# LayerNorm 1 by tiles of 516, 344 and 172 tokens, the last block by 392, 344, 184 and 112, and halves of 516 read as 256 and 260 columns

### What does this kernel compute?

```python
def block_out(x, o_attn, c, w_out, ln1_g, ln1_b, w_up, w_down, ln2_g, ln2_b):
    mixed = jnp.concatenate([o_attn, c], axis=-1)              # 2048 channels
    z = jnp.einsum('nte,ed->ntd', mixed, w_out)                # 2048 x 2048
    h = layer_norm(DN_ALPHA * x + z, ln1_g, ln1_b)
    f = jnp.einsum('ntf,fd->ntd', jnp.square(jax.nn.relu(jnp.einsum('ntd,df->ntf', h, w_up))), w_down)
    return layer_norm(DN_ALPHA * h + f, ln2_g, ln2_b)          # w_up 2048 x 8192
```

### What was edited?

- LayerNorm 1 works on tiles `LT` of 516, 344 and 172 tokens. The 344 and 172 tiles are computed side by side, the latter four channel tiles behind, each in a single bank out of six. Normalization steps are drained by two instead of four in the output projection; tile 1's statistics follow step 17, tile 2's come after the second tile of `up0`.
- The last block's tiles `TL` are 392, 344, 184 and 112 tokens; the 344 tile straddles the halves, so `up7` computes it as 124 + 220 columns.
- A half is read as 256 and 260 columns, and written to columns 256 to 771 of a pair of banks, so that other engines see it as one contiguous run. The rows of `oA`, `cB` and the sums `h_*` are 520 elements apart instead of 516. `up0`, `Ux` and the first tile of `out` use it.

```diff
-TL = [(0, 516), (516, 264), (780, 144), (924, 108)]
+ROW = 520
+LT = [(0, 516), (516, 344), (860, 172)]
+TL = [(0, 392), (392, 344), (736, 184), (920, 112)]

+def xr_order():
+    order = [(0, dc) for dc in range(16)]
+    for st in range(20):
+        order += [(t, dc) for t, dc in ((1, st), (2, st - 4)) if 0 <= dc < 16]
+    return order

 # back_order()
-    for t in range(2):
-        for dc in range(16):
-            steps.append(("out", t, dc))
-            xr_load()
-            if t == 1:
-                if dc in (1, 3, 5):
-                    steps.append(("wp", dc // 2))
-                if dc == 13:
-                    steps.append(("wp", 3))
-                if dc == 0:
-                    steps.append(("stat", 0))
-                    todo += norm_order(0)
-                else:
-                    drain(4)
-    drain(99)
+    for dc in range(16):
+        steps.append(("out", 0, dc))
+        xr_load()
+    for st in range(20):
+        for t, dc in ((1, st), (2, st - 4)):
+            if 0 <= dc < 16:
+                steps.append(("out", t, dc))
+                xr_load()
+                if t == 2 and dc in (1, 3, 5, 13):
+                    steps.append(("wp", (1, 3, 5, 13).index(dc)))
+        if st == 0:
+            steps.append(("stat", 0))
+            todo += norm_order(0)
+        elif st == 17:
+            drain(99)
+            steps.append(("stat", 1))
+            todo += norm_order(1)
+        else:
+            drain(2)
     steps.append(("hsave", 0))
     for t in range(2):
         for i in range(8):
             ...
             steps.append(("up0", fc, t))
             if t == 0:
-                if i == 0:
-                    steps.append(("stat", 1))
-                    todo += norm_order(1)
-                drain(6)
+                if i == 1:
+                    drain(99)
+                    steps.append(("stat", 2))
+                    todo += norm_order(2)
+                drain(4)

 # back_banks(): ("out", 0), up0 and ("stat", 0) take pairs (2 * (i % 3), 2)
-        wide = s[0] in ("out", "up0") or (s[0] in ("up7", "dn7") and s[2] == 0)
-        if wide or s[0] == "stat" or s == ("statL", 0):
+        if s[0] == "up0" or s == ("stat", 0) or s[:2] == ("out", 0):
             bank[s] = (2 * (i % 3), 2)
             i += 1
-        elif s[0] in ("up7", "dn7"):
+        elif s[0] in ("out", "up7", "dn7"):
             bank[s] = (j % 6, 1)
             j += 1

-    xTP_d = din("xTP", [2, 16, 128, HALF])
+    xTP_d = din("xTP", [16, 128, NT])

 # two(bank): what the other engines read of a pair of banks
-        return psum[:, bank:bank + 2, 0:n // 2]
+        return psum[:, bank * 512 + 256:bank * 512 + 256 + HALF]

 # wide(bank, terms, event)
-                for a in range(2):
-                    mm = pe.h.matmul(banks[bank + a][:, 0:HALF // 2], w, x[:, a * (HALF // 2):(a + 1) * (HALF // 2)],
-                                     start=(i == 0), stop=(i == n - 1))
+                pe.h.matmul(banks[bank][:, 256:512], w, x[:, 0:256], start=(i == 0), stop=(i == n - 1))
+                mm = pe.h.matmul(banks[bank + 1][:, 0:HALF - 256], w, x[:, 256:HALF], start=(i == 0), stop=(i == n - 1))

 # up7
+                n0, n = TL[t]
+                for f in range(2):
+                    x0, x1 = max(n0, f * HALF), min(n0 + n, (f + 1) * HALF)
+                    if x0 < x1:
+                        mm = narrow(banks[b][:, x0 - n0:x1 - n0],
+                                    [(w[:, (1, 0, 3, 2)[2 * f2 + c // 8], c % 8, :],
+                                      (oA if c < 8 else cB)[f][:, c % 8, x0 - f * HALF:x1 - f * HALF]) for c in range(16)])
```

More of the change, by code:

```diff
@@ L156 @@
 N_RING = WSTEP[("up7", 7, 0)]
+def xr_order():
[3 more added lines that the diff above has]
+    return order
+XRL = xr_order()
 def norm_order(t):
@@ L174, in xr_load @@
     def xr_load():
-        if xr_next[0] < 32:
+        if xr_next[0] < len(XRL):
             steps.append(("xr", xr_next[0]))
@@ L396, in at @@
         return nc.alloc_sbuf_tensor_at(name, list(shape), dt, offset=off).ap()
-    XC = region(33024)
+    XC = region(33280)
     XO = region(34048)
@@ L404, in _build @@
     TMP = region(11392)
-    SM = region(8000)
+    SM = region(7744)
     assert cur[0] <= nc.sbuf_top, (cur[0], nc.sbuf_top)
@@ L430, in _build @@
     eps_c = small("eps_c", [128, 1], F32, 4)
-    assert so[0] <= SM + 8000, so[0] - SM
-    psum = nc.alloc_psum_tensor("psum", [128, 8, 512], F32).ap()
-    banks = [psum[:, i, :] for i in range(8)]
+    assert so[0] <= SM + 7744, so[0] - SM
+    psum = nc.alloc_psum_tensor("psum", [128, 8 * 512], F32).ap()
+    banks = [psum[:, i * 512:(i + 1) * 512] for i in range(8)]
     slots = at("slots", SL, [128, 6, 16, 128], BF16)
@@ L452, in _build @@
     QT = at("QT", XC, [128, 8, NT], BF16)
-    cB = [at("cB%d" % i, XC + 16512 + i * 8256, [128, 8, HALF], BF16) for i in range(2)]
-    kv_off = [XO + 16512, XO + 24768, CV + 25152, SL, SL + 8224]
+    cB = [at("cB%d" % i, XC + 16640 + i * 8320, [128, 8, ROW], BF16) for i in range(2)]
+    kv_off = [XO + 16640, XO + 24896, CV + 25152, SL, SL + 8224]
     kc = [at("kc%d" % i, o, [128, 2048], BF16) for i, o in enumerate(kv_off)]
@@ L463, in _build @@
     ao_s = at("ao_s", TMP + 10240, [8, 512], BF16)
-    oA = [at("oA%d" % i, XO + i * 8256, [128, 8, HALF], BF16) for i in range(2)]
+    oA = [at("oA%d" % i, XO + i * 8320, [128, 8, ROW], BF16) for i in range(2)]
     wo_off = [SL + i * 4096 for i in range(6)] + [CV + 8768 + i * 4096 for i in range(4)] \
-        + [XO + 16512 + (i // 2) * 8256 + (i % 2) * 4096 for i in range(4)] + [XC + i * 4096 for i in range(2)]
+        + [XO + 16640 + (i // 2) * 8320 + (i % 2) * 4096 for i in range(4)] + [XC + i * 4096 for i in range(2)]
     wo = [at("wo%d" % i, o, [128, 2048], BF16) for i, o in enumerate(wo_off)]
@@ L471, in _build @@
     acc = at("acc", KTO, [128, 16, NT], F32)
-    ones2 = at("ones2", XO + 32992, [128, 128], F32)
+    ones2 = at("ones2", XO + 33152, [128, 128], F32)
     tmp = [at("tmp%d" % i, TMP + i * 2080, [128, HALF], F32) for i in range(5)]
-    ln1 = [[at("ln1_%s%d" % (x, t), XC + 8192 + (2 * t + i) * 2080, [128, HALF], F32) for i, x in enumerate("SQ")]
+    ln1 = [[at("ln1_%s%d" % (x, t), XC + 8320 + (0, 4160, 6912)[t] + i * (2080, 1376, 704)[t], [128, LT[t][1]], F32)
+            for i, x in enumerate("SQ")] for t in range(3)]
+    ln2 = [[at("ln2_%s%d" % (x, t), SM + (2 * t + i) * 1568, [128, 392], F32) for i, x in enumerate("SQ")]
            for t in range(2)]
-    ln2 = [[at("ln2_%s%d" % (x, t), SM + t * 4160 + i * (2080, 1056)[t], [128, (HALF, 264)[t]], F32)
-            for i, x in enumerate("SQ")] for t in range(2)]
-    h_sum = {x: at("h_" + x, o, [128, 8, HALF], BF16) for x, o in (("TA", XC), ("TD", XC + 8256), ("TE", XO + 16512))}
+    h_sum = {x: at("h_" + x, o, [128, 8, ROW], BF16) for x, o in (("TA", XC), ("TD", XC + 8320), ("TE", XO + 16640))}
     H = {"B11": oA[0], "B12": oA[1], "TB": oA[1], "B21": cB[0], "TC": cB[0], "B22": cB[1], **h_sum}
@@ L484, in _build @@
     raw = [at("raw%d" % i, o, [128, 4, 1024], BF16)
-           for i, o in enumerate((CV + 17024, XO + 24768, SL + 8192, SL + 16384))]
-    last_w = [at("last_w%d" % i, o, [128, 4, 1024], BF16) for i, o in enumerate((XC, XC + 8256, XO + 16512, CV + 512))]
+           for i, o in enumerate((CV + 17024, XO + 24960, SL + 8192, SL + 16384))]
+    last_w = [at("last_w%d" % i, o, [128, 4, 1024], BF16) for i, o in enumerate((XC, XC + 8320, XO + 16640, CV + 512))]
     X52 = [at("X52_%d" % i, o, [128, 2, 1024], BF16) for i, o in enumerate((CV + 29344, SL))]
@@ L650, in xr_load @@
         if k >= 5:
-            sp.wait_ge("acc", "out", (k - 5) // 16, (k - 5) % 16)
-        sp.h.dma_start(out=xr[k % 5], in_=xTP_d[k // 16, k % 16]).then_inc(*M.up16("xr%d" % (k % 5), k))
+            sp.wait_ge("acc", "out", *XRL[k - 5])
+        t, dc = XRL[k]
+        t0, n = LT[t]
+        sp.h.dma_start(out=xr[k % 5][:, :n], in_=xTP_d[dc][:, t0:t0 + n]).then_inc(*M.up16("xr%d" % (k % 5), k))
     def sp_att(sp):
@@ L1150, in _build @@
     BB = back_banks(BACK)
-    SQ1 = [(t, dc) for t in range(2) for dc in range(1, 16)]
+    SQ1 = [(t, dc) for t, dc in XRL if dc > 0]
     SQ2 = [s[1:] for s in BACK if s[0] == "dn7" and s[1] > 0]
@@ L1183, in x_before, with two @@
         return U_STEPS[k - 2] if k >= 2 else None
-    def two(bank, n=HALF):
-        return psum[:, bank:bank + 2, 0:n // 2]
-    def as_two(ap):
-        return ap.rearrange("p (a n) -> p a n", a=2)
+    def two(bank):
+        return psum[:, bank * 512 + 256:bank * 512 + 256 + HALF]
     def out_of(step):
         b, nb = BB[step]
-        if nb == 2:
-            return two(b), as_two
-        return ps(b, TL[step[2]][1]), lambda ap: ap
+        return two(b) if nb == 2 else ps(b, (LT if step[0] == "out" else TL)[step[1] if step[0] == "out" else step[2]][1])
     def temp_of(b, p, q):
@@ L1211, in stats_of @@
         if kind == "stat":
```

(77 more changed lines are left out.)

56 lines of the change are left out of this document (26 added, 30 removed).

### What does the profiler show before the change?

The page is one execution under the profiler, slowest core; times in us unless marked ns, Lnnn a source line. Parts: engine busy times, 40 slices in busy tenths (PEclk is TensorE's granted clock), DMA queues, the critical chain, the costliest instruction groups (busy, mean ns, idle before and its releaser), DMA issues.

```text
span 1612.7 us, 32250 instructions; the slowest of 8 cores (1604.5 to 1612.7 us)
## 1 busy us (share of the span) xinstructions
PE 1526.4 (95%) x12348; PEld 1153.5 (72%) x12348; DVE 936.8 (58%) x1291; ACT 512.8 (32%) x1029; POOL 326.7 (20%) x295
## 2 busy tenths in 40 slices
PE   4899999999979999899999999999999999999986
PEld 2466556887647688778677687786776877768876
DVE  0499999899646535662454544444444444441874
ACT  0011222432767612353023041150330411303566
POOL 2010000000021123402042140240421503200432
PEclk9999999999989999999999999999999999999988
DMA  9785774356399863525444746547447444682122
GB/s 131 117 143 101 149 150 118 96 119 116 65 156 166 160 140 88 130 53 105 79 79 79 131 80 105 105 83 127 79 82 128 80 82 77 136 153 53 47 90 78
DMA packets 78454, 171.72 MB, mean 106 GB/s; under 512 B 25264, under 2 KB 53328, under 8 KB 69088
## 3 DMA queue, kind: packets, MB, share of 16 engines
q0 software_dynamic: 38288, 114.53, 43.1%
q1 hardware_dynamic: 40016, 55.12, 13.3%
HBM read 260.78 MB, written 40.17 MB: 187 GB/s over the span
## 4 chain that ended last, share of the span: by engine, by line
PE 85%; DMA 6%; ACT 3%; issue 2%; DVE 2%; POOL 1%; DVEq 0%; ACTq 0%; POOLq 0%; SPq 0%
PE psum L1318 31%; PE psum L1397 24%; PE psum L675 23%; PE psum L1330 3%; DMA slots<-winP 3%; DMA vc<-cvP 3%; DVE acc L1597 1%; ACT cB L870 1%; DMA v<-vscr 1%; ACT acc L1547 1%; PE psum L1434 1%; PE psum L767 1%; PE psum L806 0%; POOL ln_Q L1228 0%; PE psum L773 0%
## 5 line engine op out<-in xcount | busy, mean ns | idle before, releaser
L1397 PE MATMUL psum<-hid,raw 128*128 128x344 bf16 x2688 | 393.3, 309 | 1.6 <-ACT hid L1517 1.6
L1397 PEld LDWEIGHTS psum<-hid,raw 128*128 128x128 bf16 x2688 | 262.9, 98 | 130.4 <-issue 1.9
L1005 DVE SCALAR_TENSOR_TENSOR cacc<-u_ext,pch_s,cacc 128x1062 f32<-128x1062 bf16 x210 | 264.4, 1314 | 1.0
L675 PE MATMUL psum<-xo_s,slots 128*128 128x344 bf16 (+2 forms) x1440 | 217.0, 313 | 5.5 <-DMA slots<-winP 5.5
L1683 DVE TENSOR_TENSOR acc<-psum,acc 128x344 f32<-128x344 f32 x240 | 123.9, 516 | 152.7 <-PE psum L1397 152.7
L675 PEld LDWEIGHTS psum<-xo_s,slots 128*128 128x128 bf16 x1440 | 141.4, 98 | 80.8 <-issue 6.2
L1506 ACT COPY tmp<-psum 128x516 f32<-128x516 f32 x72 | 42.0, 584 | 378.9 <-PE psum L1318 378.9
L1228 POOL TENSOR_TENSOR ln_Q<-ln_Q,tmp 128x516 f32<-128x516 f32 (+3 forms) x90 | 89.7, 996 | 183.7 <-ACT tmp L1541 99.3
L1266 POOL TENSOR_TENSOR raw<-raw 128x2048 bf16<-128x2048 bf16 x24 | 97.7, 4070 | 144.1 <-DVE X L1627 144.1
L525 POOL DMA_DIRECT2D slots<-winP x38 | 20.3, 546 | 386.6 <-PE psum L675 352.5
L1318 PE MATMUL psum<-oA,raw 128*128 128x258 bf16 x768 | 93.6, 273 | 3.3 <-ACT tmp L1497 3.2
(11 more groups left out here) (175 smaller groups left out, 2257.0 us busy)
## 6 DMA issues: line engine op xcount, KB each, us to landing
raw<-wupP POOLq DMA_DIRECT2D x32, 1024.0 KB, 8.3
raw<-wdnP POOLq DMA_DIRECT2D x28, 1024.0 KB, 8.2
slots<-winP POOLq DMA_DIRECT2D x38, 512.0 KB, 10.5
xr<-xTP SPq DMA_DIRECT2D x32, 258.0 KB, 3.6
wo<-woutP POOLq DMA_DIRECT2D x16, 512.0 KB, 21.8
ks<-ck SPq DMA_DIRECT2D x8, 1020.0 KB, 9.5
vs<-cv SPq DMA_DIRECT2D x8, 1020.0 KB, 13.4
xo_s<-xo POOLq DMA_DIRECT2D x8, 532.0 KB, 24.9
```

What stands on the lines that cost most here:

```text
L675: mm = pe.h.matmul(out, l, r, start=(i == 0), stop=(i == n - 1))
L1005: dve.h.scalar_tensor_tensor(out=o, in0=i_, scalar=pch[:, ch, j:j + 1], in1=o, op0=ALU.mult, op1=ALU.add).then_inc(*M.up("tap", ch, j))
L1397: mm = pe.h.matmul(ps(b, n), w[:, (1, 0, 3, 2)[2 * h2 + f2], j % 2, p, :], hid[(4 * blk + p) % 5][:, f2, t0:t0 + n], start=(k == 0), stop= ...
```

### How long did it take before?

| what | value |
|---|---|
| median of 3 runs | 1618.88 us (1618.77 to 1794.68) |
| the profiled execution's own time | 1613.79 us |
| its span, slowest core | 1612.7 us (cores 1604.5 to 1612.7) |
| granted TensorE clock, mean of the cores | 0.981 to 0.986 |
| TensorE busy | 1526.4 us (95%), 12,348 matmuls |
| VectorE, ScalarE, GpSimd busy | 58%, 32%, 20% |
| chain that ended last | PE 85%, DMA 6%, ACT 3%, issue 2%, DVE 2% |
| output projection | about 570 to 689 us of the span |
| up block 0, then blocks 1 to 6 | 689 to 752, then to 1452 us |
| last block with LayerNorm 2 | 1452 to 1613 us |

### Faster or slower?

The edit saved 0.82% of the run time.

| | before | after |
|---|---|---|
| median | 1618.88 us (3 runs, 1618.77 to 1619.10) | 1605.89 us (4 runs, 1602.36 to 1608.30) |
| ratio | | 0.9918, 95% interval 0.9894 to 0.9942 |
| the profiled execution's own time | 1613.79 us | 1602.36 us |
| span, slowest core | 1612.7 us | 1601.1 us |
| granted clock, cores | 0.981 to 0.986 | 0.984 to 0.987 |

A forecast was written before the change was run, and what follows sets the result against it. The prediction took TensorE, 95% busy, to bound the kernel. Its terms, 6 + 1.5 + 7 + 3 + 2 = 19.5 us off 1618.9, gave 1599.5 us, range 1591 to 1611 us.

The forecast's parts named there:

- A pair of 256 and 260 columns takes 220.2 to 221.8 ns instead of 223.8, 6 us in all: Output projection, first up block and 24 seven-product steps: 2,112 pairs of matmuls get shorter, 4 to 8 us off, 6 taken.
- The last block's matmuls give 1.5 us, its waits 2: Last block: fewer matmuls of half-filled width, 1.5 us; a shorter wait for tile 1's sum, 2 us net.
- Two norm steps at a time over six single banks remove the waits of the output projection, 7 us: Output projection: TensorE's 6.7 us of waits and the lower clock after the longest would mostly go, 7 us off.
- Only 172 tokens are left in the first up block, 3 us go: First up block: normalization of the second half held TensorE 3.2 us; with 172 tokens left, 3 us go.
- Nothing changes ahead of the output projection: Stages up to the end of attention: the prediction gave them no term in its sum.
- the rivals: Whole kernel: about 1625 us if 260 columns cost as much as 264 and small instructions put VectorE or GpSimd behind.
- the chances of the forecast: Whole kernel: faster by over 2% 0.04, within 2% 0.94, slower by over 2% 0.02.

### Why the forecast of 1599.5 us was near, and what was wrong in it

The kernel after took 1605.9 us, 13.0 less than the 1618.9 before; 1599.5, or 19.5 less, was forecast with a range of 1591 to 1611 (1618.9 less 19.5 is 1599.4). Behind attention the profiled execution gained 15.5 us. The outcome has two main causes: a half of the tokens costs TensorE 3.7 ns less per pair of matmuls, and the last block has fewer and shorter waits. Each was shown alone: with the halves alone the kernel took 1608.1 against 1616.5 us, 8.4 us off (ratio 0.9948, 0.9900 to 0.9997), and with the last block's tiles and banks alone that block took 151.7 instead of 159.9 us. LayerNorm 1 by three tiles, alone, gave 2.9 us by the medians (ratio 0.9975, 0.9947 to 1.0003) and 1.5 us in its two stages, where the forecast had 10. That the total came near is in part luck: the pairs gave 1.8 us more than forecast and the last block 4.6 more, against 7 to 9 less around LayerNorm 1.

- *A pair of 256 and 260 columns takes 220.2 to 221.8 ns instead of 223.8, 6 us in all.* The size was right, just past the good end: 220.0 against 223.7 ns, 7.8 us over 2,112 pairs. The reason was wrong, so the size was luck. The forecast took 258 columns to cost what 264 do. What counts is where the read starts: in pairs, 258 columns took 109.2 ns from a multiple of 16 bytes and 112.6 to 112.8 ns from 4, 8 or 12 bytes behind one. Before, rows were 1,032 bytes apart and the second half began at byte 516, so three of four reads were off. Rows of 1,040 bytes with the old split gave 221.9 ns a pair, the new split with the old rows 222.2, both together 220.0. So the new split alone, which is all that the forecast counted, would have given 1.5 ns a pair or 3.2 us, under the 4 us at the low end of its term, and the pitch of the rows is half of this gain. The contiguous run in PSUM has none of it that shows: undone singly, the split costs 1.9 ns and the rows 2.2, already more than 3.7 together, and the first half of an even row took 109.2 ns with and without it. Nor is it the start alone: single matmuls of 264 columns took 112.5 ns with reads from 0 and from 8 bytes past a multiple of 16 alike. Dearer were only reads that start off 16 bytes exactly where the read before them stopped; this is read from the traces and was not tested by a kernel, and all of them were matmuls of pairs.
- *The last block's matmuls give 1.5 us, its waits 2.* The block gained 8.1. TensorE's waits fell by 4.7 us (mean of the cores, 15.1 to 10.4), of which the wait for tile 1's sum is 2.5 (3.2 to 0.8). The mean granted clock of the block rose from 0.945 to 0.961, which over some 152 us is about 2.4 more (an estimate). The rest, 1.0, is what shorter matmuls give. The term was mis-sized: the clock was left out, and the larger second tile was taken to give back to ScalarE what it did not; the waits for ScalarE's hidden tiles fell from 8.3 to 6.6 us.
- *Two norm steps at a time over six single banks remove the waits of the output projection, 7 us.* This step failed. The stage gained 2.6 us, of which 1.9 are shorter matmuls (512 times 3.7 ns), and its waits went from 8.8 to 7.6. The waits aimed at, those for VectorE's evictions, went from 6.7 to 3.9. Six single banks of 344 and 172 columns hold the columns of three pairs, so TensorE could run ahead no further than before; what changed is that a burst of normalization on VectorE is about 5 us long and not 11. At the same time VectorE got more to do: an eviction of 516 took 0.69 us and those of 344 and 172 take 0.51 + 0.33, and so with the sums. And the loads of x became 43 instead of 27 on the same five buffers, so that VectorE waited up to 3.2 us for one and TensorE 1.5 us (mean of the cores) for the sum of tile 1 behind it. With those loads left out that wait was gone, the stage's waits fell to 5.9 us and the stage to 121.4 us; 3.8 us of waits for VectorE's own work remained, and 2.1 for attention's output, which stand in the kernel before too. The fp32 matmuls that add up tile 1's statistics, some 1.6 us (0.82 us for each two), also run in this stage now and no longer in the next.
- *Only 172 tokens are left in the first up block, 3 us go.* This step failed too: the waits rose from 3.3 to 4.5 us. The stage gained 1.1 us, though its pairs gave 0.9 and the statistics, for 172 instead of 516 tokens, 1.2. The forecast looked at VectorE, whose part did shrink, although the 3.2 us that it read from the trace before were already waits for ScalarE's temporaries. ScalarE writes h for the tokens behind the first tile in 32 small pieces instead of 16, beside the rectified squares, and ends at 725.5 us, 7.9 us behind VectorE. With 258 of 344 columns of one tile taken from it, the stage's waits fell to 2.2 us and the stage to 71.8.
- *Nothing changes ahead of the output projection.* This stood behind the sum unsaid. Its first matmul came 5.4 us later in the profiled execution, 4.5 of it in attention, whose code is the same. Over the eight kernels profiled attention took 111.8 to 116.7 us, and one whose code there differed from the change's by the later loads of x alone took 112.9. This spread is as large as a term of the sum.

The Trainium skill, "TensorE: Matmul & The Clock Gate", section "Wait — 56ns, not 53.3ns?", gives the start-to-start time of back-to-back matmuls at the full clock as the columns divided by 2.4 GHz plus about 2.5 ns. This trace agrees for 344, 256 and 260 columns: 145.8, 109.1 and 110.8 ns measured against 145.8, 109.2 and 110.8. For 258 columns the rule makes 110.0 ns; in pairs, measured were 109.2 from a multiple of 16 bytes and 112.6 to 112.8 from elsewhere, so there the measurement decides.

By that page's rule alone a pair of halves would cost 220.0 ns before as well as after, and the change of the halves would have brought nothing; that the kernel with the halves alone was 8.4 us shorter speaks against it. This case was among neither the rivals nor the chances of the forecast.

### What carries over to other kernels?

Compare the start-to-start time of the same matmul at different offsets before blaming its size. Here a pair of bf16 matmuls that read on where the one before stopped cost up to 3.7 ns more when that point was off a multiple of 16 bytes; a split at 256 columns and 8 bytes of padding per row mended it. Matmuls whose reads do not touch cost 0.3 ns more at most. When a tile is cut to shorten a wait, count what the cut multiplies on every engine behind it (evictions, sums, loads through a fixed number of buffers), and count buffers in columns, not in pieces. Read a gain from the stages themselves when another stage varies by several us from run to run.

### What did the runs show of the hardware?

- Start-to-start of a matmul of 258 bf16 columns in a pair at the full granted clock: 109.2 ns when the moving operand starts at a multiple of 16 bytes within its tensor, 112.6 to 112.8 ns at 4, 8 or 12 bytes past one; of 256 columns 108.3 to 109.1 and 112.6 ns, of 260 columns 110.0 to 110.8 and 113.4 ns. Wherever it took longer the read also started exactly where the read before it stopped; whether that or being in a pair is the second condition was not tested.
- Where it does not, the start counts for little: 264 columns 112.5 ns with starts at 0 and at 0 and 8 in turn, 344 columns 145.8 and 145.8, 172 columns 74.2 and 74.5. Which unit takes the time was not tested, nor other types.
- Beside three loads of 1 MB, in the same 50 us of the output projection, a load of x of 344 columns (172 KB) took 5.0 us to land, with 15 loads of 86 KB between them; one of 516 columns (258 KB) took 3.8 us in the kernel before.
- Attention, with the DMA engines busy for most of it, took 111.8 to 116.7 us as the mean of 8 cores in eight profiled executions of kernels that share its code.
